# V's weights ahead of x, one sweep over the first layer's rows, and output sums copied by ScalarE

## The diff under test

GpSimd asks for V's weights before its first small loads. In the first layer the 16 row tiles are transposed in one sweep, with V's matmuls behind each four, and all four gate blocks come after; ScalarE's and VectorE's orders follow. The later loads of that stage are asked for at other tiles. In both layers the three copies of a block's output sums go from VectorE to ScalarE, each behind the exponential of the following item; a new semaphore tells ScalarE when OS has been read. The steps of the combination are put at fixed items by a new table.

```diff
-COMBINE_AT = [((0, 1), (2, 3), (4, 5), (6,))] + 3 * [((0, 1), (2,), (3,), (4,), (5,), (), (6,))]
+COMBINE = [[] for _ in range(len(ITEMS) + 8)]
+for _n, _g in enumerate(BLOCK_END):
+    _short = _n % 4 == 3
+    for _part, _at in enumerate((1, 1, 2, 2, 3, 3, 5) if _short else (1, 1, 2, 3, 4, 5, 7)):
+        COMBINE[_g + _at].append((_n // 4, _n % 4, _part))
...
# pe_program, first layer
                 for t in range(4 * tb, 4 * tb + 4):
                     v_tile(t)
-                if tb == 1:
-                    ga_block(0)
-            for tb in range(1, 4):
+            for tb in range(4):
                 ga_block(tb)
...
# act_program, first layer
-            for t in range(8):
+            for t in range(16):
                 x_squares(l, t)
                 if t >= 2:
                     tr_out(l, t - 2)
-            tr_out(l, 6)
-            tr_out(l, 7)
-            ga_block(0)
-            for t in range(8, 16):
-                x_squares(l, t)
-                if t >= 10:
-                    tr_out(l, t - 2)
             tr_out(l, 14)
             tr_out(l, 15)
-            for tb in range(1, 4):
+            for tb in range(4):
                 ga_block(tb)
...
# act_program, attention
+        def o_out(h, qb, b):
+            wait_full(("O", l, h, qb, b))
+            if b == 4 and 16 * l + 4 * h + qb > 0:
+                act.wait_ge(S.osu, 16 * l + 4 * h + qb)
+            a, n = 3 * (b - 4), 2 if b == 6 else 3
+            drain(act.copy(out=M.OS.rearrange("p j m c -> p (j m c)")[:, a * 130:(a + n) * 130],
+                           in_=PS[:, b, 0:n * 130]), b)
         for g, (h, qb, kt, r) in enumerate(ITEMS):
             c0 = 128 * max(r, 0)
             b = wait_full(("S", l, g))
             drain(act.activation(out=M.PTB[:, g % 3, :, c0:512], in_=PS[:, b - 1:b + 1, c0:512], func=AF.Exp,
                                  scale=0.125), b)
+            if g > 0 and ITEMS[g - 1][3] > 0:
+                o_out(ITEMS[g - 1][0], ITEMS[g - 1][1], ITEMS[g - 1][3] + 3)
+        o_out(3, 3, 6)
...
# dve_program, first layer
-            for t in range(8):
-                x_scaled(l, t)
-            for t in range(8):
-                v_out(t)
-            for t in range(8, 16):
-                x_scaled(l, t)
-            for t in range(8, 16):
+            for tb in range(4):
+                for t in range(4 * tb, 4 * tb + 4):
+                    x_scaled(l, t)
+                if tb > 0:
+                    for t in range(4 * tb - 4, 4 * tb):
+                        v_out(t)
+            for t in range(12, 16):
                 v_out(t)
...
# dve_program, attention
-        for g, (h, qb, kt, r) in enumerate(ITEMS):
-            if r in (1, 2, 3):
-                o_out(h, qb, r + 3, 2 if r == 3 else 3)
-            for kind, hh, n in BACKGROUND[g]:
...
+        for g in range(len(COMBINE)):
+            for kind, h, n in BACKGROUND[g] if g < len(ITEMS) else ():
                 if kind == "QK":
-                    qk_out(hh, n)
+                    qk_out(h, n)
                 else:
-                    te_out(hh, n)
...
+                    te_out(h, n)
+            for h, qb, part in COMBINE[g]:
+                combine(h, qb, part)
...
# pool_program
+    load()
     pool.dma_start(out=M.IDENT[:], in_=M.ident_d).then_inc(S.ident, 16)
     pool.dma_start(out=M.MA[:], in_=M.mask_a_d).then_inc(S.mask, 16)
     pool.dma_start(out=M.MB[:], in_=M.mask_b_d).then_inc(S.mask, 16)
...
-                if t in (2, 6, 10):
+                if t in (4, 9):
                     load()
                 x_rstd(l, t)
```

More of the change, by code:

```diff
@@ L186, in build @@
     S.const, S.lam, S.ones, S.xs = sem("consts_done"), sem("lam_done"), sem("ones_done"), sem("xs_done")
-    S.dve, S.oss, S.onb, S.pl = sem("dve_step"), sem("o_squares"), sem("onb_done"), sem("pooled")
+    S.dve, S.osu, S.oss, S.onb, S.pl = sem("dve_step"), sem("o_sums_used"), sem("o_squares"), sem("onb_done"), sem("pooled")
     S.mv, S.lnc, S.vnb, S.yc = sem("sgu_stats"), sem("sgu_coefs"), sem("vnb_done"), sem("yc_mixed")
@@ L772, in te_out @@
                                            op0=ALU.mult, op1=ALU.mult), b)
[L774 to L779, removed]
         def combine(h, qb, part):
@@ L788, in combine @@
             elif part == 1:
+                stepped()
                 step(dve.tensor_scalar(out=M.RS[:, :, 1], in0=M.RS[:, :, 1], scalar1=ST[:, 14 + l:15 + l], scalar2=None,
@@ L792, in combine @@
             elif part == 2:
-                step(dve.tensor_tensor(out=M.T1[:], in0=M.OS[:, :, 1, 0:128], in1=rs[1], op=ALU.mult))
+                stepped()
+                dve.tensor_tensor(out=M.T1[:], in0=M.OS[:, :, 1, 0:128], in1=rs[1], op=ALU.mult).then_inc(S.osu, 1)
             elif part == 3:
+                dve.wait_ge(S.osu, 16 * l + 4 * h + qb + 1)
                 step(dve.tensor_tensor(out=M.OUN[:], in0=M.OUN[:], in1=M.T1[:], op=ALU.add))
             elif part == 4:
+                stepped()
                 step(dve.tensor_tensor(out=M.T1[:], in0=M.OUN[:], in1=M.OUN[:], op=ALU.mult))
-            else:
[L799 to L807, removed]
+            elif part == 5:
+                stepped()
+                dve.tensor_reduce(out=M.OSS[:], in_=M.T1[:], op=ALU.add, axis=mybir.AxisListType.X).then_inc(S.oss, 1)
+            else:
+                n = 4 * h + qb
+                dve.wait_ge(S.orstd, 16 * l + n + 1)
+                if n >= 2:
+                    wait_full(("TE", l, (n - 2) // 4, (n - 2) % 4))
+                dve.tensor_tensor(out=M.ONB[:, n % 2, :, :], in0=M.OUN[:],
+                                  in1=M.OR[:, 1, :].unsqueeze(2).to_broadcast([128, 4, 128]),
+                                  op=ALU.mult).then_inc(S.onb, 1)
         for h, u in FIRST_QK:
@@ L813, in dve_program @@
         dve.wait_ge(S.lam, 7)
-        block, parts = None, []
-        for g, (h, qb, kt, r) in enumerate(ITEMS):
-            if r in (1, 2, 3):
-                o_out(h, qb, r + 3, 2 if r == 3 else 3)
-            for kind, hh, n in BACKGROUND[g]:
+        for g in range(len(COMBINE)):
+            for kind, h, n in BACKGROUND[g] if g < len(ITEMS) else ():
                 if kind == "QK":
-                    qk_out(hh, n)
+                    qk_out(h, n)
                 else:
-                    te_out(hh, n)
[L825 to L839, removed]
+                    te_out(h, n)
+            for h, qb, part in COMBINE[g]:
+                combine(h, qb, part)
         dve.memset(M.PIN[:, :, 0:16], 0.0)
```

## What the kernel has to compute

```python
h = rms_norm(x, pre_g)
z = h @ w_in            # split into q, k, v, g_a, p_in, g_b, s_u, s_v, g_c
o = softmax(q1 k1^T) v - lam * softmax(q2 k2^T) v    # 4 heads, chunk-causal
y_a = rms_norm(o, subln_g) * (1 - lam_init)
y_b, y_c = multi_scale_pool(p_in), spatial_gating(s_u, s_v)
ys = stack([y_a, y_b, y_c]) * silu(stack([g_a, g_b, g_c]))
out = sum_over_branches(sigmoid(h @ w_merge + b) * (ys @ w_branch)) @ w_out
x = x + rms_norm(out, post_g)
```

## Baseline

| | us |
|---|---|
| time, median of 3 runs (lowest to highest) | 1618.85 (1616.54 to 1619.61) |
| profiled execution, its own time | 1619.8 |
| its span, slowest core | 1618.6 |
| TensorE matmul busy | 1440.3 (89%) |
| VectorE busy | 732.5 (45%) |
| ScalarE busy | 682.6 (42%) |
| GpSimd busy | 441.6 (27%) |
| largest shares of the chain that ended last | TensorE 71%, VectorE 9%, issue 8%, GpSimd 5%, DMA 4% |

### One profiled run, no edit

One profiled execution on the slowest core, in us unless ns is written; L12 is line 12 of the kernel. 1 busy time (PEld: TensorE's weight loads), 2 busy tenths in 40 slices (PEclk: granted clock), 3 DMA queues, 4 the chain that ended last, 5 costly groups with the idle time before them and its releaser, 6 DMA issues.

```text
span 1618.6 us, 25573 instructions; the slowest of 8 cores (1605.7 to 1618.6 us)
## 1 busy us (share of the span) xinstructions
PE 1440.3 (89%) x8579; PEld 699.2 (43%) x8736; DVE 732.5 (45%) x1093; ACT 682.6 (42%) x958; POOL 441.6 (27%) x490
## 2 busy tenths in 40 slices
PE   0689898889987999999979998889998799999997
PEld 0344454444433444444434454445443344443443
DVE  2224456567446222533363355546943822252225
ACT  3335565565443222333342465557444422232222
POOL 2110011014114333633451001101320523353335
PEclk9889999999998999999999999999999999999999
DMA  9221111020522345354313211011041214446342
GB/s 259 42 28 14 15 27 25 3 28 1 88 44 43 59 68 74 50 98 88 53 27 59 27 15 27 1 27 28 1 72 32 57 32 86 69 132 122 69 82 105
DMA packets 43421, 88.04 MB, mean 54 GB/s; under 512 B 2464, under 2 KB 33696, under 8 KB 39200
## 3 DMA queue, kind: packets, MB, share of 16 engines
q0 software_dynamic: 36816, 65.62, 25.8%
q1 hardware_dynamic: 6192, 19.99, 3.5%
q10 hardware_dynamic: 288, 0.79, 0.2%
HBM read 143.62 MB, written 8.39 MB: 94 GB/s over the span
## 4 chain that ended last, share of the span: by engine, by line
PE 71%; DVE 9%; issue 8%; POOL 5%; DMA 4%; ACT 3%; DVEq 0%; POOLq 0%; ACTq 0%; SPq 0%
PE PS L474 19%; PE PS L238 13%; PE PS L484 9%; PE PS L245 7%; PE PS L315 7%; PE PS L369 6%; PE PS L349 4%; PE PS L505 3%; DMA RING<-w_in_p 2%; POOL OR L1048 1%; DMA RING<-w_c 1%; ACT PTB L578 1%; DVE OT L955 1%; DVE OSS L799 1%; POOL ST L1004 1%
## 5 line engine op out<-in xcount | busy, mean ns | idle before, releaser
L474 PE MATMUL PS<-HT,RING 128*128 128x512 bf16 x1508 | 346.9, 384 | 10.6 <-DMA RING<-w_c 4.7
L578 ACT ACTIVATE PTB<-PS 128x1024 bf16<-128x1024 f32 (+1 forms) x320 | 267.4, 902 | 157.5 <-PE PS L349 79.9
L238 PE MATMUL PS<-HT,RING 128*128 128x512 bf16 x1250 | 285.3, 383 | 6.4 <-DVE YA L771 4.0
L937 DVE TENSOR_TENSOR M<-PS,GT 128x512 f32<-128x512 f32 x192 | 132.4, 691 | 344.7 <-PE PS L484 247.3
L665 ACT ACTIVATE GT<-PS,VPP 128x512 bf16<-128x512 f32 x192 | 131.7, 687 | 330.6 <-PE PS L474 330.6
L474 PEld LDWEIGHTS PS<-HT,RING 128*128 128x128 bf16 x1536 | 151.4, 99 | 194.1 <-issue 19.4
L369 PE MATMUL PS<-VA,PTB 128*128 128x130 bf16 x2176 | 183.7, 224 | 21.9 <-DVE OS L778 21.8
L238 PEld LDWEIGHTS PS<-HT,RING 128*128 128x128 bf16 x1280 | 124.9, 99 | 152.6 <-issue 11.0
L369 PEld LDWEIGHTS PS<-VA,PTB 128*128 128x128 bf16 x2176 | 126.1, 99 | 89.1 <-issue 82.5
L1078 POOL TENSOR_TENSOR M<-M 128x512 f32<-128x512 f32 x64 | 80.7, 1260 | 278.8 <-DVE M L937 278.8
L245 PE MATMUL PS<-RING,HT 128*128 128x512 bf16 x499 | 116.1, 390 | 19.1 <-DMA RING<-w_in_p 18.0
(11 more groups left out here) (100 smaller groups left out, 1514.3 us busy)
## 6 DMA issues: line engine op xcount, KB each, us to landing
RING<-w_c POOLq DMA_DIRECT2D x32, 1152.0 KB, 10.0
RING<-w_in_p POOLq DMA_DIRECT2D x14, 1024.0 KB, 11.4
X<-x SPq DMA_DIRECT2D x16, 512.0 KB, 15.2
RING<-w_out_p POOLq DMA_DIRECT2D x8, 1024.0 KB, 9.7
y<-X SPq DMA_DIRECT2D x16, 512.0 KB, 2.7
RING<-w_in_p POOLq DMA_DIRECT2D x8, 512.0 KB, 7.5
POSTG<-post_g_rep SPq DMA_DIRECT2D x2, 512.0 KB, 16.7
PREG<-pre_g_rep ACTq DMA_DIRECT2D x1, 512.0 KB, 6.6
```

The costliest lines, as they stand in the source:

```text
L238: ins = pe.matmul(out=PS[:, b, :], lhsT=W[:, k, col0:col0 + 128], rhs=HT[:, k, tb * 512:(tb + 1) * 512], start=(k == 0), stop=(k == 7))
L474: ins = pe.matmul(out=PS[:, b, :], lhsT=W[:, (n * 8 + k) * 128:(n * 8 + k + 1) * 128], rhs=HT[:, k, tb * 512:(tb + 1) * 512], start=(k == ...
L578: drain(act.activation(out=M.PTB[:, g % 3, :, c0:512], in_=PS[:, b - 1:b + 1, c0:512], func=AF.Exp, scale=0.125), b)
L937: drain(dve.tensor_tensor(out=(M.M0, M.M1, M.M1)[n][:], in0=PS[:, b, :], in1=M.GT[:, n, :], op=ALU.mult), b)
```

## A guess before measuring

TensorE was taken to bound both places where the change acts, with only its standing still or chains of small steps counting. From 1618.85 us, 20 gained in the first stage and 5 lost in attention gave 1604 us, range 1584 to 1622.

## On the chip

New time over old: 1.0092, so slower.

The changed kernel takes 1633.88 us (median) against 1618.34 us before: 1.0092 of the time, 95% interval 1.0069 to 1.0114. It is 15 us slower. The forecast was 1604 us.

What follows compares the result with a forecast made beforehand.

Steps and rivals of the forecast that it cites:

- 27 us of delay: Attention: ScalarE's copies, 1.5 us per block and 48 us in 32 blocks, delay exponentials; 27 us given back.
- 22 us of removed waits: Attention: TensorE's 21.8 us of waits for VectorE's copies of the output sums go, counted as 22 us removed.
- 5 us lost: Attention in sum: 27 us given back against 22 us removed, 5 us lost.
- the delay as alike in more than half of the 32 blocks: Attention: nearly half the blocks hide the copies behind a Q or K projection; elsewhere next scores wait for the delayed exponential.
- The strongest way to end slower: Attention: every block's end stalls 2 us as exponentials behind copies wait for matmuls; 64 us against 42 gained, 1641 us.
- 26 us gained: First stage: V's 18 us wait goes, and the wait for tiles 8 to 11 shrinks to that of tiles 4 to 7.
- 6 us given back: First stage: V's megabyte competes with x, and the identity matrix lands behind V in the same queue; some 6 us.
- 20 us net: First stage in sum: about 26 us gained less some 6 us given back, about 20 us.
- ScalarE's room on average: Attention stages: ScalarE is busy 128 of 213 us, so it has room on average.

## Looking back

### Why the forecast was wrong

**The main cause.** The kernel became 15 us slower because the steps of the softmax combination were moved one item later; ScalarE's copies alone do not make it slower. With the steps put back at their old items and everything else as changed, the kernel took 1610.5 us, 0.9935 of the time before (0.9916 to 0.9955); as changed it took 1633.9 us, 1.0092. Attention, from the first scores to the last weighted matmul, is 427.3 us for both layers before, 445.8 us changed, and 419.9 us with the steps put back. So attention lost 18.5 us and the first stage gained 4.1 us, where 5 and 20 had been forecast.

**How one item costs that much.** VectorE works in order and takes an item's copies of Q and K before that item's steps of the combination. A step that is due one item later can land behind a copy that must wait for a projection of 1.89 us in TensorE. Two things hang on those steps. First, the transposes of the normalised output: TensorE's wait for them rose from 5.1 to 24.4 us, in 24 of the 32 blocks. With the steps late and the copies back in VectorE, attention took 437.1 us, 10.7 us more than with the first stage's half alone. Second, six times in the run the next block is short, and its first copy must wait until VectorE has read the shared buffer of sums. ScalarE then stood 24.4 us in all, with the exponentials behind it. A second buffer for the sums, with the steps still late, took 14.5 us out of attention, and the kernel came to 1621.4 us. So the late steps cost 10.7 us with VectorE's copies and 25.9 us with ScalarE's.

**The step of the forecast that failed in attention.** It summed the copies' durations and put 27 us of delay against 22 us of removed waits, 5 us lost. It did not price the move of the steps at all, though the new table stood in the diff; that move is the 25.9 us. What it did price came out better than forecast: with the steps at their old places, attention takes 419.9 us with ScalarE's copies and 426.4 us with VectorE's (both with the first stage changed), 6.5 us gained. The 21.8 us of waits went as forecast, and exponentials held TensorE 32.5 us instead of 13.6, so 18.9 us came back where 27 had been put down.

The forecast also took the delay as alike in more than half of the 32 blocks. In the kernel before, the 21.8 us are 18 waits, three at each of the six short blocks, and there VectorE's copies stand between steps of the combination of the block before:

```profile
193.02 0.33 PE L369 MATMUL PS<-VA,PTB 128*128 128x130 bf16 x3 [0.19 <-DVE OS L778]
194.88 0.33 PE L369 MATMUL PS<-VA,PTB 128*128 128x130 bf16 x3 [1.53 <-DVE OS L778]
197.12 0.38 PE L369 MATMUL PS<-VA,PTB 128*128 128x130 bf16 x2 [1.91 <-DVE OS L778]
```

```profile
193.58 0.69 DVE L799 TENSOR_REDUCE OSS<-T 128x4 f32<-128x512 f32 x1
194.18 0.55 DVE L778 COPY OS<-PS 128x390 f32<-128x390 f32 x1
195.94 0.69 DVE L806 TENSOR_TENSOR ONB<-OUN,OR 128x512 bf16<-128x512 f32 x1 [1.21 <-POOL OR L1048]
196.55 0.42 DVE L778 COPY OS<-PS 128x260 f32<-128x260 f32 x1
```

ScalarE's copies wait for the same chain at the same six blocks: with the steps put back it still stood 17.0 us for the reading of the buffer, which keeps the gain small. What the old places and a second buffer together would give was not tried.

**The strongest way to end slower** was said to be an exponential delayed behind each copy, at 2 us in each of 32 blocks, 1641 us. The sign and the stalled engine were right, but not the shape: the long stalls are the six at short blocks, and what ends ScalarE's wait there is VectorE. Matmuls account for part of it only: at such a place the copy stood 4.11 us; with a second buffer, where only the weighted matmuls held it, it stood 1.90 us.

**The step that failed in the first stage.** The forecast was 26 us gained and 6 us given back, 20 us net; the first scores came 4.1 us earlier. With this half alone the kernel took 0.9967 of the time before, about 5 us less. The term that failed is the 26 us: 18 for TensorE's wait for V's weights, and 8 for its wait for row tiles 8 to 11, which was to shrink to that for tiles 4 to 7.

V could not come 18 us earlier. With V asked for at 3.39 us, behind the small loads, V's matmuls began at 35.58 us, and waited for V alone; asked for at 16.94 us, in the kernel before, at 41.96 us. So 13.6 us of earlier asking brought 6.4 us, while the loads of x were under way on the same DMA engines, which from 6 to 45 us were busy for 90% of the time or close to it, before and after. And in the kernel before, TensorE stood 7.9 us in front of tiles 8 to 11 and 3.8 us in front of tiles 4 to 7: the shrinking that was forecast is 4.1 us, and it came, but 8 had been counted.

The 6 us given back, for the identity matrix behind V and for the competition with x together, were near what the first of the two cost. The identity matrix and the masks, 80 KB behind V in one queue, landed about 34 us into the run, so the first transpose began at 33.88 us and not at 16.72. Asked for ahead of V, they landed in 13 us, the first transpose began at 17.62 us and the first scores came 6.6 us earlier, at 122.3 us instead of 128.9. The competition with x shows in V's 6.4 us. The sum is thus about 6.4 + 4.1 - 6.6 = 3.9 us, against the 4.1 us measured.

The Trainium skill, in "DMA: Bandwidth & Descriptors", section "Queues, rings and completion order", says that each DMA engine takes packets in turn from the queues that have work. The trace agrees as far as it shows: with V asked for first, the median load of x landed 21.3 us after it was asked for, against 15.2 us before. The same page, section "Two DMAs through the same engine are not ordered", says that within one queue of an engine descriptors start in order. The trace agrees here too: the mask behind V landed after 29.9 us, and ahead of V after 12.9 us.

**What held.** The stages that the change acts on, the wait for V's weights that vanished from TensorE's rows, the shorter wait of tiles 8 to 11 and ScalarE's room on average (busy for 150.9 of 225 us of an attention stage) were as said. The forecast's range ended at 1622 us, 12 us short.

### What to carry to other kernels

When work moves to another engine, read the order of the engine it leaves as well: a step that slips behind the copy of another stage's result out of PSUM inherits that copy's wait. Follow who reuses the buffer; a wait that leaves one engine can come back on another, in front of the work that matters. And a small load that the first instruction needs belongs ahead of a large one in the same queue.

### What the hardware showed

A wait of TensorE can cost more than its length. After the 2.34 us wait at a short block of the changed kernel the matmuls behind it slowed: eight weighted ones took 1.04 us instead of 0.63 us, and for 6.8 us from 252.10 us on the granted clock was at the lower of its two levels, 1.2 instead of 2.4 GHz. With two buffers the wait was 0.80 us there and the eight took 0.63 us. On the slowest core the mean granted clock over layer 0's attention was 0.95 of full speed in the changed kernel and 1.00 with two buffers, the full level of 2.4 GHz throughout:

```profile
129.00:343.00 214.00, 183.89 (x1820) 102.52 (x1818) 95.31 (x164) 150.92 (x208) 21.69 (x34) 1.00 0.13 19
```

One core is not enough here: in the changed kernel the other seven had 0.97. In the mean of eight cores and both layers, attention looks like this:

| us, both layers | before | changed | steps put back | two buffers |
|---|---|---|---|---|
| attention | 427.3 | 445.8 | 419.9 | 431.3 |
| TensorE's waits in it | 46.1 | 65.6 | 42.6 | 58.4 |
| time at the lower clock | 40.5 | 29.4 | 20.5 | 7.3 |

Two buffers took 7.2 us of waits away, but attention became 14.5 us shorter; the other half comes with 22 us less at the lower clock. The 6.5 us that ScalarE's copies gain at the old places are of the same kind: with the first stage's half alone the waits are 46.2 us and the time at the lower clock 38.8 us. But less waiting does not by itself mean a higher clock: the kernel before waited 19.5 us less than the changed one and had 11 us more at the lower level. There, at the three waits of a short block (193 to 197 us, 3.6 us in all), the lower level began at 195.4 us. So the clock does not explain why the changed kernel is slower than the one before, and its share in the other differences is worked out from these rows, not tried by itself.

ScalarE's copy of 128x390 values out of PSUM took 0.48 us where VectorE's took 0.55 us.
